# Three experts of layer two loaded straight from f32, without a bf16 copy

### What is the reference?

```python
def hier_moe(xn, ...):                    # once per layer, after the mixer
    # group top-1, then top-2 of the 4 experts of that group, per token
    expert_id = g_idx * EXPERTS_PER_GROUP + e_idx            # (T,2)
    combine = ...                                            # (T,16), 2 nonzeros per row
    y = jnp.zeros_like(xf)
    for e in range(N_EXPERTS):                               # 16
        hdn = jax.nn.silu(xf @ w_gate[e]) * (xf @ w_up[e])
        y = y + combine[:, e:e + 1] * (hdn @ w_down[e])
    return y

for i in range(DEPTH):                                       # 2
    h = h + (conformer_conv if i == 0 else moba_attention)(rms_norm(h))
    h = h + hier_moe(rms_norm(h))
    h = h + sigmoid(rms_norm(h) @ ple_w_gate[i]) * (p[i] @ ple_w_proj[i])
```

### What does the change do?

Layer two now reads experts 0, 1 and 2 from f32 into the ring as layer one does with its six. Their nine casts are gone, 39 remain, spread over the same steps. Expert 1 is loaded as soon as the first attention output projection has started, expert 0 when that projection has ended, expert 2 behind the gathers of the first two experts. The spares of layer two take the two passes of layer one.

```diff
-ND = 6
+ND = (6, 3)
...
         def direct(l, e):
-            return l == 0 and e < ND
+            return e < ND[l]
...
@@ pool_spare_w
             for j in range(6):
-                if l == 0:
-                    G.indirect_dma_start(ring[:, i, j * 2048:(j + 1) * 2048], None, w16_rows[l],
-                                         bass.IndirectOffsetOnAxis(ovb[:, j, e - NE:e - NE + 1], 0),
-                                         bounds_check=last_w16, oob_is_err=False).then_inc(*d_wov[e - NE].up(l, j, 'copy'))
-                else:
-                    G.indirect_dma_start(ring[:, i, j * 2048:(j + 1) * 2048], None, w16_rows[l],
-                                         bass.IndirectOffsetOnAxis(ov0[:, 2 + j, e - NE:e - NE + 1], 0)
-                                         ).then_inc(*d_wov[e - NE].up(l, j))
-            if l == 0:
-                G.wait_ge(*d_wov[e - NE].at(l, 5, 'copy'))
-                for j in range(6):
-                    G.indirect_dma_start(ring[:, i, j * 2048:(j + 1) * 2048], None, w32_rows[l],
-                                         bass.IndirectOffsetOnAxis(ov0[:, 2 + j, e - NE:e - NE + 1], 0),
-                                         bounds_check=last_own, oob_is_err=False).then_inc(*d_wov[e - NE].up(l, j))
+                G.indirect_dma_start(ring[:, i, j * 2048:(j + 1) * 2048], None, w16_rows[l],
+                                     bass.IndirectOffsetOnAxis(ovb[:, j, e - NE:e - NE + 1], 0),
+                                     bounds_check=last_w16[l], oob_is_err=False).then_inc(*d_wov[e - NE].up(l, j, 'copy'))
+            G.wait_ge(*d_wov[e - NE].at(l, 5, 'copy'))
+            for j in range(6):
+                G.indirect_dma_start(ring[:, i, j * 2048:(j + 1) * 2048], None, w32_rows[l],
+                                     bass.IndirectOffsetOnAxis(ov0[:, 2 + j, e - NE:e - NE + 1], 0),
+                                     bounds_check=last_own[l], oob_is_err=False).then_inc(*d_wov[e - NE].up(l, j))
...
@@ pool_B
             if l == 1:
                 G.wait_ge(*pe_o.at(0, 0))
+                pool_own_w(l, seq[1])
                 G.dma_start(out=iota[:], in_=iot_d).then_inc(*d_io.up(1))
...
+            else:
+                G.wait_ge(*pe_o.at(NTT - 1, NC8 - 1))
+                pool_own_w(l, seq[0])
...
             pool_load_x(l, 0)
             pool_load_x(l, 1)
-            if l == 0:
-                pool_own_w(l, seq[2])
+            pool_own_w(l, seq[2])
```

More of the change, by code:

```diff
@@ L241, in emit @@
     w32_rows = [w_moe[l].rearrange("e p (a n) -> (e p a) n", n=2048) for l in range(2)]
-    w16 = [nc.dram_tensor(f"w16_{l}", [NE - (0 if l else ND), 128, 3 * NIN], BF16, kind="Internal").ap() for l in range(2)]
+    w16 = [nc.dram_tensor(f"w16_{l}", [NE - ND[l], 128, 3 * NIN], BF16, kind="Internal").ap() for l in range(2)]
     w16_rows = [w16[l].rearrange("e p (a n) -> (e p a) n", n=2048) for l in range(2)]
@@ L284, in emit @@
         d_cast = [[sig(f'd_cast{l}_{e}', 16) for e in range(NE)] for l in range(2)]
-        d_own = [sig(f'd_own{i}', 16) for i in range(ND)]
+        d_own = [sig(f'd_own{i}', 16) for i in range(max(ND))]
         d_ring = [sig(f'd_ring{i}', 16) for i in range(NBR)]
@@ L301, in emit @@
                    dv_ys, dv_cb, dv_tc, dv_at, dv_pj, po_init, po_ln, po_xn, po_h, d_par, *d_x0, *d_x, *d_w1, d_w2, d_io,
-                   d_zy, *d_cast[0][ND:], *d_cast[1], *d_own, *d_ring, *d_xr, *d_xt, *d_xo, *d_wov, *d_y, *d_yo, *d_gb, d_wc, *d_wh, d_wo]
+                   d_zy, *d_cast[0][ND[0]:], *d_cast[1][ND[1]:], *d_own, *d_ring, *d_xr, *d_xt, *d_xo, *d_wov, *d_y, *d_yo, *d_gb, d_wc, *d_wh, d_wo]
         h = at("h", [128, NC8, S_LEN], F32, BASE)
@@ L522, in cast @@
         def cast(l, e, j):
-            G.dma_start(out=w16[l][e - (0 if l else ND), :, j * NIN:(j + 1) * NIN].rearrange("p (a n) -> p a n", n=2048),
+            G.dma_start(out=w16[l][e - ND[l], :, j * NIN:(j + 1) * NIN].rearrange("p (a n) -> p a n", n=2048),
                         in_=w_moe[l][e, :, j * NIN:(j + 1) * NIN].rearrange("p (a n) -> p a n", n=2048)
@@ L539, in pool_A @@
                     G.wait_ge(*pe_pw1.at(tt, c, 'g'))
-                    cast(0, ND + n // 3, n % 3)
+                    cast(0, ND[0] + n // 3, n % 3)
                     n += 1
@@ L549, in pool_A @@
                 for _ in range(4):
-                    if n < 3 * (NE - ND):
-                        cast(0, ND + n // 3, n % 3)
+                    if n < 3 * (NE - ND[0]):
+                        cast(0, ND[0] + n // 3, n % 3)
                         n += 1
@@ L560, in pool_A @@
                                     op=ALU.subtract).then_inc(*po_ln.up(tt, c))
-            while n < 3 * (NE - ND):
-                cast(0, ND + n // 3, n % 3)
+            while n < 3 * (NE - ND[0]):
+                cast(0, ND[0] + n // 3, n % 3)
                 n += 1
@@ L797, in sp_load_w @@
                 Y.dma_start(out=ring[:, i, j * NIN:(j + 1) * NIN],
-                            in_=w16[l][e - (0 if l else ND), :, j * NIN:(j + 1) * NIN]).then_inc(*d_ring[i].up(l, e, j))
+                            in_=w16[l][e - ND[l], :, j * NIN:(j + 1) * NIN]).then_inc(*d_ring[i].up(l, e, j))
         def sp_rows(l, tt):
@@ L824, in sp_B @@
                 Y.wait_ge(*pe_o.at(NTT - 1, NC8 - 1))
-            sp_load_w(l, 0)
             sp_rows(l, 3)
-            sp_load_w(l, 1)
+            for n in range(2):
+                sp_load_w(l, n)
             for i in range(12, 16):
@@ L846, in emit @@
         last_row = G.to_reg(S_LEN - 1)
-        last_own, last_w16 = G.to_reg(ND * 768 - 1), G.to_reg((NE - ND) * 768 - 1)
+        last_own = [G.to_reg(ND[l] * 768 - 1) for l in range(2)]
+        last_w16 = [G.to_reg((NE - ND[l]) * 768 - 1) for l in range(2)]
         def pool_load_x(l, n):
@@ L1478, in dv_spares @@
             V.wait_ge(*r.now())
[L1479 to L1486, removed]
+            V.tensor_scalar(out=va[:], in0=ov[:, 0, :], scalar1=float(ND[l]), scalar2=float(NE * 768), op0=ALU.is_lt,
+                            op1=ALU.mult).then_inc(*r.up())
+            V.wait_ge(*r.now())
+            V.tensor_scalar(out=va[:], in0=va[:], scalar1=float(-ND[l] * 768), scalar2=None, op0=ALU.add).then_inc(*r.up())
+            V.wait_ge(*r.now())
+            V.tensor_tensor(out=ovb[:], in0=ovf[:, 2:8, 0:NSP], in1=va[:, 0:NSP].unsqueeze(1).to_broadcast([128, 6, NSP]),
+                            op=ALU.add).then_inc(*r.up())
             V.tensor_copy(out=ov0[:], in_=ovf[:, :, 0:NSP]).then_inc(*r.up(l, 'ov'))
@@ L1872, in pool_C @@
                     n = CAST_SLOTS.index(s)
-                    cast(1, n // 3, n % 3)
+                    cast(1, ND[1] + n // 3, n % 3)
         def sp_C1():
@@ L2081, in pool_D @@
             for n in range(len(CAST_SLOTS), n0):
-                cast(1, n // 3, n % 3)
+                cast(1, ND[1] + n // 3, n % 3)
             at_step = {}
-            for n in range(n0, 3 * NE):
-                at_step.setdefault((n - n0) * (NG - NW) // (3 * NE - n0), []).append(n)
+            for n in range(n0, 3 * (NE - ND[1])):
+                at_step.setdefault((n - n0) * (NG - NW) // (3 * (NE - ND[1]) - n0), []).append(n)
             for g in range(NG):
```

### Where does the old version spend its time?

One profiled execution on the slowest core, in us unless ns is written; L12 is line 12 of the kernel. 1 busy time (PEld: TensorE's weight loads), 2 busy tenths in 40 slices (PEclk: granted clock), 3 DMA queues, 4 the chain that ended last, 5 costly groups with the idle time before them and its releaser, 6 DMA issues.

```text
span 2018.8 us, 35387 instructions; the slowest of 8 cores (1997.2 to 2018.8 us)
## 1 busy us (share of the span) xinstructions
PE 1685.4 (83%) x11754; PEld 948.5 (47%) x11754; DVE 957.9 (47%) x1776; ACT 814.3 (40%) x1350; POOL 439.6 (22%) x469
## 2 busy tenths in 40 slices
PE   5897857867989769588889999999894999998688
PEld 1343312334545436454346666666442555554643
DVE  3586845662433213266754454453355343322375
ACT  2331246432212112156657777776232222222163
POOL 0002023313211332444300100000002111231455
PEclk9898969987999879799889999999997999999799
DMA  8999999888999999838999999999017699999742
GB/s 163 175 112 112 138 129 128 198 178 213 259 266 272 222 237 268 266 125 112 114 118 113 129 119 116 115 113 127 7 42 239 210 311 308 293 323 271 245 150 110
DMA packets 90435, 360.66 MB, mean 179 GB/s; under 512 B 13523, under 2 KB 14163, under 8 KB 67968
## 3 DMA queue, kind: packets, MB, share of 16 engines
q0 software_dynamic: 45120, 190.25, 59.2%
q1 hardware_dynamic: 44544, 166.88, 25.6%
q10 hardware_dynamic: 576, 1.05, 0.2%
HBM read 421.66 MB, written 160.96 MB: 289 GB/s over the span
## 4 chain that ended last, share of the span: by engine, by line
PE 65%; DMA 10%; DVE 8%; issue 7%; ACT 7%; POOL 1%; SPq 1%; DVEq 0%; ACTq 0%; another core or an unknown queue 0%; POOLq 0%
PE ps L1104 15%; PE ps L1117 7%; PE ps L2172 5%; DMA ysd<-ysb 5%; PE ps L593 4%; PE ps L1935 4%; PE ps L1892 3%; PE ps L610 3%; PE ps L2291 3%; PE ps L2238 2%; PE ps L2268 2%; PE ps L2196 2%; PE ps L1084 2%; DMA h<-xT 2%; PE ps L2243 2%
## 5 line engine op out<-in xcount | busy, mean ns | idle before, releaser
L1104 PE MATMUL ps<-xTT,ring 128*128 128x384 bf16 (+1 forms) x2304 | 374.0, 325 | 42.0 <-DMA ring<-w_moe,ov 14.7
L1104 PEld LDWEIGHTS ps<-xTT,ring 128*128 128x128 bf16 x2304 | 222.9, 102 | 192.3 <-issue 63.0
L2342 ACT ACTIVATE pt<-ps,cst_s 128x512 bf16<-128x512 f32 (+1 forms) x352 | 196.1, 587 | 82.3 <-PE ps L2243 48.7
L1576 DVE TENSOR_TENSOR hdn<-ps,sgs 128x384 bf16<-128x384 f32 (+1 forms) x144 | 75.1, 527 | 270.9 <-PE ps L1104 218.7
L1117 PE MATMUL ps<-ring,hdn 128*128 128x512 bf16 x800 | 179.7, 381 | 4.2 <-DVE hdn L1576 4.2
L1216 ACT ACTIVATE sgs<-ps 128x384 f32<-128x384 f32 (+1 forms) x144 | 66.4, 468 | 234.4 <-PE ps L1104 185.6
L523 POOL DMA_DIRECT2D w<-w_moe x78 | 40.5, 521 | 508.2 <-PE ps L2243 205.7
L1935 PE MATMUL ps<-xgC,wpg 128*128 128x512 bf16 x512 | 125.4, 389 | 15.8 <-DVE xgC L2012 14.0
L1587 DVE COPY ysb<-ps 128x512 f32<-128x512 f32 x100 | 69.2, 692 | 143.1 <-DMA ysd<-ysb 56.3
L1226 ACT COPY ysb<-ps 128x512 f32<-128x512 f32 x100 | 58.6, 586 | 193.9 <-PE ps L1117 107.4
L593 PE MATMUL ps<-xgA,w 128*128 128x512 bf16 x512 | 122.7, 395 | 8.9 <-DVE xgA L502 6.5
(11 more groups left out here) (272 smaller groups left out, 2707.7 us busy)
## 6 DMA issues: line engine op xcount, KB each, us to landing
w<-w_moe POOLq DMA_DIRECT2D x78, 1024.0 KB, 31.9
ring<-w SPq DMA_DIRECT2D x78, 1024.0 KB
ysd<-ysb SPq DMA_DIRECT2D x90, 512.0 KB
ring<-w_moe POOLq DMA_DIRECT2D x18, 1024.0 KB, 27.6
ysd<-zt SPq DMA_DIRECT2D x4, 2048.0 KB, 127.4
xr<-xrow SPq DMA_DIRECT2D x32, 256.0 KB, 2.8
yT<-h SPq DMA_DIRECT2D x32, 256.0 KB
h<-xT SPq DMA_DIRECT2D x28, 256.0 KB, 13.8
```

Source lines behind the costliest of these rows:

```text
L1104: mm = T.matmul(PS[b][:, 0:n], lhsT=wsl(l, e, j, k, hc * 128, 128), rhs=xTT[:, m % 2, k, 0:n], start=k == 0, stop=k == NC8 - 1)
L1576: V.tensor_tensor(out=hdn[:, mi % 2, hc, 0:n], in0=PS[psr.slot('gu', l, e, hc, 1)][:, 0:n], in1=sgs[:, sgsr.slot(l, e, hc), 0:n], op=ALU.m ...
L2342: ex = A.activation(out=pt_[:, s, a:z], in_=PS[psr.slot('s', hh, i)][:, a:z], func=AF.Exp, bias=cst[:, CO['ab'] + hh * 17 + d:CO['ab'] + h ...
```

### What were the times without the change?

| what | us |
|---|---|
| time, median of 3 runs | 2019.13 (2017.38 to 2022.1) |
| time of the profiled execution | 2019.82 |
| its span on the slowest core (core 3) | 2018.8 |
| spans of the 8 cores | 1997.2 to 2018.8 |
| PE (TensorE matmul) busy | 1685.4 (83%) |

### What did the forecast say?

PE was taken as the bound in attention and in layer two's experts. A loss of 28 us at the spares less 5 us from the earlier gather made it 23 us slower: 2042 us, 8 times in 10 between 2020 and 2057 us.

### Did it help?

The kernel now needs 0.93% more time.

The kernel became slower: 2037.36 us median of 5 runs (2031.26 to 2038.67) against 2019.13 us before; ratio 1.0093, 95% interval 1.0065 to 1.0121. The profiled execution took 2037.36 us, its span is 2036.3 us, now on core 2 (the slowest core differs from run to run, so before's rows are of core 3).

What follows compares the result with a forecast made beforehand.

Steps and rivals of the forecast that it cites:

- The sum: Whole kernel: 28 us lost at layer two's spares less 5 us gained at the gather, 23 us slower, 2042 us.
- Nine copies fewer give nothing: Attention: PE is busy about 94 of 100 us and waits for no cast, so nine casts fewer give almost nothing.
- The earlier gather gives 5 us: Before layer two's first expert: PE's 15.9 us wait for tokens shrinks, as layer one's order waits 11.5 us; 5 us taken.
- The spares cost 28 us: Layer two's spares: two passes make PE wait about 40 us in all; 28 us taken as likeliest.
- The slack: Layer two's spares before: PE reaches them 33.3 and about 30 us after their slots are free, waiting for neither.
- The split: Layer two's spares: PE would wait about 22 us for the first and 18 us for the second.
- a discount: Spares: 40 us lowered to 28, as layer two lacks f32 loads of experts 3 to 5 and some spares read only copies.
- The reason given for it: Spares' weights come 55.5 and 47.6 us after slot free in layer one, since the copy pass must land before f32 starts.
- The way to the other side: Slow cores' spares hold copied experts, both passes fit into 30 us, only the gather counts: 2013 us; over 0.2% faster: 0.11.
- Unused spares read f32: Layer two's spares: an unused one takes expert 0, which now has no copy, so most spares read f32.

### Why was the prediction right, and where a step of it was not?

The change loads the first three experts of layer two from f32 and makes its two spare experts fetch their weights in two passes of indirect DMAs, first over the bf16 copies, then over f32. Forecast were 2042 us, measured 2037.36 us against 2019.13 us before.

**The main cause.** The kernel is slower because the spares of layer two get their weights too late: in the mean of the eight cores PE waited 22.7 us for them, against 4.2 us before. The larger part of it is that they now read f32, the smaller that one pass waits for another. With the two-pass spares alone put into the kernel before, it took 2040.01 us (ratio 1.0103, 95% interval 1.0066 to 1.0141); with the direct loads alone, the spares left in one pass, 2012.61 us (0.9976, 0.9949 to 1.0002). In the profiled execution of the full change PE waited 5.83 and 23.73 us for the two spares on the slowest core, where the slowest core of the kernel before waited for neither.

**The sum.** It was 28 us lost at the spares less 5 us gained at the gather. Measured were 18 us on the slowest core; its parts, in medians of the cores of one execution, were 22.8 us lost in the experts, 7.4 us gained at the gather and 3.9 us gained after the experts, which no term of the sum had; they add up to 11.5 us, as medians do not follow the slowest core. Both terms were a few us off towards too slow, and so was the sum.

**Nine copies fewer give nothing.** Right, as far as the runs show. In attention PE is the bound: from 1100 to 1400 us the DMA share fell from 1.01 to 0.63, while PE was busy for 282.02 us before (core 3) and 281.74 us after (core 2). With the spares reading copies in one pass, 39 copies measured 2001.0 us in the mean of all cores and 48 copies 1998.7 us.

**The earlier gather gives 5 us.** Right in kind and somewhat low. The wait for the first tokens lay between 15.9 and 23.3 us on the eight cores and now lies between 9.7 and 13.5 us, and the stretch from the token lists to the first matmul of the experts from 23.5 to 16.1 us, 7.4 us less. With the direct loads alone the mean of all cores fell by 9.0 us and the slowest core, which is what counts, by 5.3 us. That it was the loads of the next experts that held the gathers up was not tested apart from the rest of the new order.

**The spares cost 28 us.** Somewhat high: the experts of layer two take 22.8 us more (288.2 to 311.0 us), and the two-pass spares alone cost 21.3 us on the slowest core. The slack had been read on one core, where PE reached the spares 33.3 and about 30 us after their slots came free and waited for neither; on four other cores of the same execution PE already waited 6.8 to 9.4 us for the second spare, in one pass over copies. The split was wrong too. The waits had been taken as 22 and 18 us from layer one, before a discount. On core 2 the first spare's weights came 39.8 us after the slot was free, not 55.5 us, since here the copy pass had nothing to read and found the DMA engines nearly idle; those of the second came after 56.3 us, not 47.6 us, since its equally empty copy pass landed only 22.12 us after the last issue, while other transfers filled the engines.

**The reason given for it is the step that failed.** It was that one pass has to land before the next starts. That is the smaller part. Taken apart, against a kernel whose spares make a single pass over copies (in the mean of all cores 2001.0 us, of the slowest 2013.6 us; the six cores are those on which the first spare is unused, so that the last two rows read the same bytes):

| spares of layer two | all cores | six cores | slowest core |
|---|---|---|---|
| copy read, then an empty f32 pass | +9.4 | +9.0 | +17.6 |
| f32 read, in one pass | +17.8 | +16.6 | +17.0 |
| the change: both passes, f32 read by the unused spares | +18.1 | +21.0 | +22.9 |

On the six cores the f32 read by itself costs 16.6 of the 21.0 us, and the empty pass with the wait for it adds 4.4 us, with a standard error of about 2 us; the two single costs make 25.6 us, so they overlap in part. The slowest-core column is less sure, since the kernels of the first and third row were not measured beside the one with the single copy pass. The trace of the kernel before held this already. In layer one the second pass, over f32, began at 678.98 and 721.59 us:

```profile
678.98 0.99 POOL L898 DMA_INDIRECT ring<-w_moe,ov  x1 [12.25 <-DMA ring<-w,ovb]
...
721.59 1.00 POOL L898 DMA_INDIRECT ring<-w_moe,ov  x1 [8.01 <-DMA ring<-w,ovb]
```

PE started the two spares at 714.88 and 753.90 us, so 35.9 of the 55.5 us and 32.3 of the 47.6 us came after the copy pass had landed. The forecast came out near because it took over these whole spans, the f32 read in them, and not because its reason was the main one.

An empty pass costs its six issues and a completion, at the end of a chain that is already as long as PE's work or longer: on core 0, 37.2 us from free slot to the second spare's first matmul instead of 28.8 us, and of those 28.8 us PE had already waited 6.27 us. An f32 read costs the time of the DMA engines: in one pass over f32, PE waited 10.09 us for the bf16 weights of the expert between the spares. The Trainium skill, DMA: Bandwidth & Descriptors, section Issuing engines are not separate DMA queues, says that DMAs of all issuing engines run on the same 16 DMA engines and interleave; this wait, of a load issued by SyncE while GpSimd's f32 pass was under way, agrees.

**The way to the other side was closed.** It was that on slow cores with copied experts both passes fit into the 30 us, for 2013 us. With every unused spare sent to a copied expert, the two passes still measured 2031.2 us in the mean of the slowest core. The 2013 us (2019 less 5 is 2014) would have needed the second pass gone: without it the kernel took 2013.6 us in the same mean.

**Unused spares read f32.** Right. An unused spare takes expert 0, which lost its copy with the change. Six of the eight cores show a copy pass of the first spare that lands within 2.8 us, and with these spares sent to a copied expert the mean of all cores fell from 2019.1 to 2010.4 us.

**What stays open.** The part after the last expert is 3.9 us shorter in the median of the cores (162.1 to 158.2 us); nothing was run for it. How much of the cost of an empty pass is the wait before it and how much its own issue and completion was not separated. With the two-pass spares put into the kernel before, cores 5 to 7 lose 11.8 to 21.9 us in the experts but wait only 4.6 to 11.0 us for the spares' weights (6.8 to 9.4 us of which they waited before); PE is idle there for 5.7 to 8.0 us with no release in the profile and for 3.5 to 8.6 us on VectorE, and the cause of that is open. Why the wait for the second spare, in one pass over copies, falls on cores 4 to 7 in the kernel before and on cores 0 to 3 in that with the direct loads alone is open as well.

### What carries over to other kernels?

When the choice between two sources of data is made on the device, the default of the unused case is a choice too: moving experts 0 to 2 to the costly source also moved every idle spare there, on cores that needed no spare at all. A pass that skips all its rows is not free: it still takes its issues and its completion, and it holds up what its engine issues next. A span taken over from another place of the trace carries all that happens in it: cut it at the landing of each pass before giving a reason for it, and read the slack it meets on every core and not on one. Before a load with slack is lengthened, put its longest chain (slot free, passes, landing) beside the work that covers it; here the chain took 28.8 us on a core where PE had work for 22.5 us of it (28.8 less a wait of 6.27 us), so an addition had no slack to hide in.

### What did the runs show of the hardware?

- A DMA that converts f32 to bf16 fills the DMA engines for longer than a plain one that writes as much. In the kernel after, with the f32 pass almost alone, a share of 0.74 moved 107 GB/s by the profile's count, and plain transfers moved 324 GB/s at a share of 1.03. A spare's 3 MB took 29.7 to 31.7 us from the first issue of the f32 pass to PE's start on the four cores where PE waited for the first spare, and 15.0 to 21.9 us from the first issue to the landing where a copy was read (the kernel whose unused spares take a copied expert, first spare, eight cores), each beside other transfers.
- An indirect DMA of which every row is out of bounds completed 1.89 us after its last issue when the engines were nearly idle (share 0.13 from 1735 to 1740 us), and after 22.12 us when they were full (0.95 to 1.04 from 1770 to 1790 us, 0.57 in the 5 us after). The Trainium skill, DMA: Bandwidth & Descriptors, section Queues, rings and completion order, says under HWDGE ordering, of the DMAs of SyncE and ScalarE, that a semaphore increment lands only after every earlier write from that DMA engine, across its queues. If that holds for GpSimd's DMAs too, an empty pass waits for the full ones ahead of it, and the short and the long figure agree; but part of what filled the engines was issued by SyncE 8 us after the last DMA of the pass, and no run here separates the rule from another reason for the delay.
- The slowest core and the mean of the cores can tell different stories: the empty second pass costs 9.4 us in the mean and 17.6 us on the slowest core. The waits for the spares' weights do not tell which core is slowest: in that profile they are 6.8 to 15.3 us on cores 0 to 3 and nothing on cores 4 to 7, and the slowest core is core 5.
